# Merging the front stages of an eight-core decoder trunk, interleaving its projection with the convolution's transposes, and giving the first convolution tap to ScalarE

### What does this kernel compute?

```python
mod = cs @ ada_w[i] + ada_b[i]                  # cs = silu(c); [1024] x [1024, 6144], float32
sh1, sc1, g1, sh2, sc2, g2 = split(mod, 6)
h = rms_norm(x, norm_mix_g[i]) * (1 + sc1) + sh1
z, xbc, dt_raw, q, k, v = split(h @ w_in)       # z 2048 wide, xbc 3072 wide, dt 32 wide
xbc = silu(causal_depthwise_conv(xbc, conv_w, conv_b))     # 4 taps over time, per channel
xs, B, C = split(xbc, (2048, 2560))
dt = softplus(dt_raw + dt_bias)
...                                             # SSD scan, attention, FFN, a second layer
```

### What does the change do?

The stages `mod0`, `n0` and `z` become one. Only the first 8 of 24 blocks of 256 modulation columns (rows S1 and G1) are made ahead of the norm; the other 16 stand in the loop over the row tiles, which takes the 17 own tiles first. Each pass makes dt of a tile, its gate (own tiles) or a modulation block (the others), and transposes the tile two ahead. The modulation weights have three buffers of 1 MB, all loaded by SyncE, where there were four of 2 MB loaded by SyncE and ScalarE. Ln and Exp of the norm take two tiles at a time; VectorE copies the transposed tile, which ScalarE did.

In stage `x` the transposes of channel tile `ct - 2` stand between the pieces of tile `ct`, and so do their copies on ScalarE. The first tap with the bias is one ScalarE instruction; VectorE makes three. The four channel tiles of C (`ct` 20 to 23) take 5 of 8 pieces and 512 + 2048 rows of the convolution.

```diff
-            tensor_mod(pe, m0)
-            for t in range(32):
-                tensor_norm(pe, n0, "n0", t)
-            stage_end(pe, "n0")
...
+            def mod_product(c):
+                pe.wait_ge(*C.at("d_am%d" % (c % 3), 0, c))
+                if c >= 2:
+                    pe.wait_ge(*C.at("modev", 0, c - 2))
+                for k in range(8):
+                    mm = pe.matmul(fr.pm[c % 2][:, 0:256], csb[:, k, :], fr.wa[c % 3][:, k, :], start=(k == 0), stop=(k == 7))
+                mm.then_inc(*C.up("modmm", 0, c))
...
+            def gate(i):
+                t = fr_order[i]
+                for c4 in range(4):
+                    n = i * 4 + c4
+                    if n >= 2:
+                        pe.wait_ge(*C.at("zev", (n - 2) // 4, (n - 2) % 4))
...
+            for c in range(8):
+                mod_product(c)
+            turn(0)
+            turn(1)
+            pe.wait_ge(*C.at("d_Wz"))
+            for i in range(32):
+                mm = steps(i)
+                if i == 31:
+                    mm.then_inc(*C.up("dtmm"))
+                if i < NOT:
+                    gate(i)
+                else:
+                    mod_product(i - 9)
+                if i + 2 < 32:
+                    turn(i + 2)
+            mod_product(23)
...
+            for ct in range(24):
...
+                for tt in x_tts[ct]:
...
                     mm.then_inc(*C.up("xmm", n))
...
+                    if 0 <= ct - 2 < 20 and tt in x_turn[ct]:
+                        x_turned(ct - 2, x_turn[ct][tt])
```

ScalarE, in the merged front and in stage `x`:

```diff
+            for i in range(0, 32, 2):
+                if i + 4 < 32:
+                    square(i + 4)
+                    square(i + 5)
+                    rstd(i + 4)
+                for j in (i, i + 1):
+                    if j < NOT:
+                        gate_silu(j)
...
+            def x_first(ct, hv):
+                o, w = x_span(ct, hv)
+                act.wait_ge(*C.at("xev", x_n[(ct, hv * 4 + 3)]))
+                if ct >= 1:
+                    act.wait_ge(*C.at("xc", ct - 1, hv))
+                act.activation(xb.acc[hv][:, 0:w], xb.raw[ct % 2][:, 3 + o:3 + o + w], AF.Identity,
+                               scale=xb.cw[:, ct * 4 + 3:ct * 4 + 4], bias=xb.cbv[:, ct:ct + 1]).then_inc(*C.up("xa0", ct, hv))
...
+                    if tt == 4:
+                        if ct >= 1:
+                            x_silu(ct - 1, 0)
+                        x_first(ct, 0)
+                if ct >= 1:
+                    x_silu(ct - 1, 1)
+                x_first(ct, 1)
+            x_silu(23, 0)
+            x_silu(23, 1)
```

VectorE's taps, and the load of the gate's weights on GpSimd's queue:

```diff
-                    dve.tensor_scalar(a, rw[:, 3 + o:3 + o + 2048], xb.cw[:, ct * 4 + 3:ct * 4 + 4], xb.cbv[:, ct:ct + 1],
-                                      ALU.mult, ALU.add).then_inc(*C.up("xa", ct, hv, 0))
...
-            stage_end(pool, m0.st)
+            pool.wait_ge(*C.at("modmm", 0, 2))
             for i in range(4):
```

More of the change, by code:

```diff
@@ L26 @@
 SHARED = {
-    "product": "modmm zmm xmm qmm op fg fu fd cpa cpg taps cmm pm pq hkm bmm",
+    "product": "dtmm modmm zmm xmm qmm op fg fu fd cpa cpg taps cmm pm pq hkm bmm",
     "turned": "ntr xtr ytr attr",
-    "act_out": "zev xev qev_act stg hTc attT fs csg cu0 cuc est_act ynT",
+    "act_out": "zev xev xa0 qev_act stg hTc attT fs csg cu0 cuc est_act ynT",
     "act_stat": "sq lnv rstd al ar alh arh lmean lex2 lsq lln lrs",
@@ L324, in ffn_memory @@
             return f
-        m0 = mod_memory(0)
+        m0 = NS()
+        m0.modt = place("mod0", MOD_AT, [128, 6, D], F32)
+        m0.S1, m0.G1, m0.GA1, m0.S2, m0.G2, m0.GA2 = [m0.modt[:, j, :] for j in range(6)]
         es_dt = ExitStack()
@@ L331, in program @@
         hT = sb(es_h, "hT", [128, 8, TE], BF16)
-        es_z = ExitStack()
-        Wz = sb(es_z, "Wz", [128, 8, 2048], BF16)
-        Wdt = sb(es_z, "Wdt", [128, 8, 32], BF16)
+        fr_order = list(range(OT0, 32)) + list(range(OT0))
         with ExitStack() as es:
[L336 to L344, removed]
+            fr = NS()
+            fr.Wz = sb(es, "Wz", [128, 8, 2048], BF16)
+            fr.Wdt = sb(es, "Wdt", [128, 8, 32], BF16)
+            fr.wa = sbs(es, "adaw", 3, [128, 8, 256], F32)
+            fr.bt = sbs(es, "adab", 3, [128, 256], F32)
+            fr.gt = sb(es, "ngt", [128, 2, D], F32)
+            fr.xt = sbs(es, "xt", 4, [128, D], F32)
+            fr.hb = sbs(es, "n0hb", 4, [128, D], BF16)
+            fr.ss = sb(es, "n0ss", [128, 32, 4], F32)
+            fr.zst = sbs(es, "zst", 4, [128, 512], F32)
+            fr.dtb_b = sb(es, "dtb_b", [128, 32], F32)
+            fr.A_b = sb(es, "A_b", [128, 32], F32)
+            fr.pm = pss(es, "modps", 2, [128, 512], F32)
+            fr.pt = pss(es, "n0pt", 2, [128, 1024], BF16)
+            fr.pd = pss(es, "dtps", 2, [128, 512], F32)
+            fr.pz = pss(es, "zps", 2, [128, 512], F32)
         with ExitStack() as es:
@@ L504, in program, with x_span @@
         UCv = UC.rearrange("(c p) t -> p c t", p=128)
+        x_tts = [list(range(8)) if ct < 20 else list(range(3, 8)) for ct in range(24)]
+        x_n = {}
+        for ct in range(24):
+            for tt in x_tts[ct]:
+                x_n[(ct, tt)] = len(x_n)
+        x_turn = [{1: 0, 3: 1, 5: 2, 7: 3} if ct < 20 else {4: 0, 5: 1, 6: 2, 7: 3} for ct in range(24)]
+        def x_span(ct, hv):
+            return (1536, 512) if ct >= 20 and hv == 0 else (hv * 2048, 2048)
         q_pieces = [(0, 128)] + [(128 + i * 512, 512) for i in range(4)]
@@ L617, in sync_engine, with mod_load @@
-            for j in range(NOT):
-                sp.wait_ge(*C.at("zev", j, 3))
-                sp.dma_start(out=ZS[j * 128:(j + 1) * 128, :], in_=z.zst[j % 2]).then_inc(*C.dma("d_zs%d" % (j % 2), j))
+            def mod_load(c):
+                if c >= 3:
+                    sp.wait_ge(*C.at("modmm", 0, c - 3))
+                    sp.wait_ge(*C.at("modev", 0, c - 3))
+                sp.dma_start(out=fr.wa[c % 3], in_=wview(ada_w[0])[:, :, c * 256:(c + 1) * 256]).then_inc(*C.dma("d_am%d" % (c % 3), 0, c))
+                sp.dma_start(out=fr.bt[c % 3], in_=row(ada_b, 256, c * 256)).then_inc(*C.dma("d_am%d" % (c % 3), 0, c))
@@ new lines, in norm_load @@
+            def norm_load(i):
+                if i >= 4:
+                    sp.wait_ge(*C.at("hb", "n0", i - 4))
+                t = fr_order[i]
+                sp.dma_start(out=fr.xt[i % 4], in_=xe[t * 128:(t + 1) * 128, :]).then_inc(*C.dma("d_xt%d" % (i % 4), i))
+            for c in range(8):
+                mod_load(c)
+                if c == 2:
+                    sp.dma_start(out=fr.gt[:, 0, :], in_=row(nmg, D)).then_inc(*C.dma("d_modv", 0))
+                    sp.dma_start(out=fr.gt[:, 1, :], in_=row(nfg, D)).then_inc(*C.dma("d_modv", 0))
+                    sp.dma_start(out=fr.dtb_b, in_=row(dtb, 32)).then_inc(*C.dma("d_dtc"))
+                    sp.dma_start(out=fr.A_b, in_=row(alog, 32)).then_inc(*C.dma("d_dtc"))
@@ new lines, in sync_engine @@
+            for i in range(4):
+                norm_load(i)
+            for i in range(32):
+                if i + 4 < 32:
+                    norm_load(i + 4)
+                if 2 <= i < 2 + NOT:
+                    j = i - 2
+                    for c4 in range(4):
+                        sp.wait_ge(*C.at("zev", j, c4))
+                        sp.dma_start(out=ZS[j * 128:(j + 1) * 128, c4 * 512:(c4 + 1) * 512], in_=fr.zst[c4]).then_inc(*C.dma("d_zs%d" % c4, j))
+                if 14 <= i < 17:
+                    mod_load(i - 6)
+                elif i >= 19:
+                    mod_load(i - 8)
@@ L622, in sync_engine @@
             sp.dma_start(out=xb.cbv, in_=convb).then_inc(*C.dma("d_cwc"))
-            for ct in range(24):
-                if ct < 20:
-                    for q4 in range(4):
[L626 to L632, removed]
+            for ct in range(26):
+                if 16 <= ct - 1 < 24:
+                    o = x_span(ct - 1, 0)[0]
+                    sp.wait_ge(*C.at("xc", ct - 1, 1))
+                    sp.dma_start(out=BCF[(ct - 17) * 128:(ct - 16) * 128, o:TE],
+                                 in_=xb.xc[(ct - 1) % 2][:, o:TE]).then_inc(*C.dma("d_bc%d" % ((ct - 1) % 2), ct - 1))
+                if 0 <= ct - 2 < 20:
+                    for q4 in range(4):
+                        sp.wait_ge(*C.at("stg", ct - 2, q4))
+                        sp.dma_start(out=XSBv[:, q4 * 8:(q4 + 1) * 8, (ct - 2) * 128:(ct - 1) * 128],
+                                     in_=xb.stg[ct % 2][:, q4 * 8:(q4 + 1) * 8, :]).then_inc(*C.dma("d_xs%d" % (ct % 2), ct - 2))
             stage_end(sp, "x")
@@ L817, in tensor_engine @@
             pe.wait_ge(*C.at("d_identb"))
-            tensor_mod(pe, m0)
-            for t in range(32):
-                tensor_norm(pe, n0, "n0", t)
-            stage_end(pe, "n0")
[L822 to L827, removed]
+            pe.wait_ge(*C.at("csb", 0))
+            def mod_product(c):
[5 more added lines that the diff above has]
```

(176 more changed lines are left out.)

66 lines of the change are left out of this document (9 added, 57 removed).

### What does the profiler show before the change?

One profiled execution on the slowest core, in us unless ns is written; L12 is line 12 of the kernel. 1 busy time (PEld: TensorE's weight loads), 2 busy tenths in 40 slices (PEclk: granted clock), 3 DMA queues, 4 the chain that ended last, 5 costly groups with the idle time before them and its releaser, 6 DMA issues.

```text
span 5070.0 us, 58932 instructions; the slowest of 8 cores (5001.1 to 5070.0 us)
## 1 busy us (share of the span) xinstructions
PE 3819.4 (75%) x19886; PEld 1921.3 (38%) x19886; DVE 1929.3 (38%) x2197; ACT 1570.7 (31%) x2659; POOL 717.4 (14%) x494
## 2 busy tenths in 40 slices
PE   6287788699854444438888869799962997459998
PEld 2143444344312222224444434455631443125556
DVE  0304777421277777714555511222202100432222
ACT  0534555211212222214455410232203432224332
POOL 0500000000023333300000012211103000431111
PEclk9598888899866666665555579899985998779988
DMA  7623223344431121164232264611174004563110
GB/s 235 165 116 78 56 53 91 85 109 106 124 114 49 56 59 59 44 161 136 65 106 90 58 130 140 137 55 46 47 240 105 17 26 101 135 141 85 42 59 26
DMA packets 386993, 475.09 MB, mean 94 GB/s; under 512 B 235216, under 2 KB 293520, under 8 KB 377488
## 3 DMA queue, kind: packets, MB, share of 16 engines
q1 hardware_dynamic: 313664, 360.60, 23.0%
q0 software_dynamic: 60560, 85.56, 9.7%
q10 hardware_dynamic: 12480, 25.17, 1.6%
HBM read 399.74 MB, written 139.80 MB: 106 GB/s over the span
## 4 chain that ended last, share of the span: by engine, by line
PE 65%; DVE 11%; DMA 7%; issue 7%; ACT 6%; POOL 1%; SPq 1%; DVEq 0%; ACTq 0%; POOLq 0%
PE pff_u L1227 7%; PE pff_u L1232 7%; PE pff_u L1244 7%; PE pf2a_u L856 7%; PE p_s_u L1048 5%; PE pfc_u L1133 4%; PE pf2d_u L895 4%; PE modps_u L1183 3%; PE pf_u L1095 3%; PE p_o_u L1077 2%; PE pf2b_u L841 2%; PE pf2d_u L916 2%; PE pf2d_u L907 2%; DVE Mt_u L1743 2%; PE p_o_u L1073 1%
## 5 line engine op out<-in xcount | busy, mean ns | idle before, releaser
L1227 PE MATMUL pff_u<-hTf_u,Wg_u 128*128 128x384 bf16 (+1 forms) x2112 | 375.0, 323 | 3.0 <-ACT hTf_u L1594 3.0
L856 PE MATMUL pf2a_u<-hT_u,Wc_u 128*128 128x512 bf16 x1536 | 361.4, 399 | 18.4 <-DMA Wc_u<-hy_w_in 18.1
L1851 DVE TENSOR_TENSOR Pbl_u<-Ptl_u,Ep_u 128x512 bf16<-128x512 f32 x384 | 264.6, 692 | 272.4 <-ACT Ptl_u L1447 262.4
L1668 DVE SCALAR_TENSOR_TENSOR acc_u<-raw_u,cw_u,acc_u 128x2048 f32<-128x2048 f32 x144 | 338.6, 2351 | 15.3 <-DVE acc_u L1668 0.5
L1447 ACT ACTIVATE Ptl_u<-p_s_u 128x512 f32<-128x512 f32 (+1 forms) x400 | 232.5, 585 | 353.7 <-PE p_s_u L1048 311.4
L1048 PE MATMUL p_s_u<-Qp_u,Kp_u 64*128 64x128 bf16 (+4 forms) x1520 | 327.2, 339 | 19.7 <-DMA Qp_u<-Qd 19.7
L1244 PE MATMUL pff_u<-Wd_u,hid_u 128*128 128x512 bf16 x1452 | 336.3, 393 | 0.0
L2003 DVE TENSOR_TENSOR hid_u<-sgl_u,pff_u 128x384 bf16<-128x384 f32 (+1 forms) x264 | 137.2, 521 | 472.2 <-PE pff_u L1232 368.1
L2065 POOL TENSOR_TENSOR Dm_u<-tri_u,dtAall_u 128x512 f32<-128x512 f32 x136 | 184.2, 1360 | 755.4 <-PE p_seg_u L943 526.6
L943 PE MATMUL p_seg_u<-Dm_u,ustr_u 128*128 128x512 f32 x272 | 218.7, 910 | 94.6 <-ACT Lt_u L1373 84.8
L1232 PE MATMUL pff_u<-hTf_u,Wub_u 128*128 128x384 bf16 (+1 forms) x1536 | 270.7, 322 | 0.0
(11 more groups left out here) (246 smaller groups left out, 5551.8 us busy)
## 6 DMA issues: line engine op xcount, KB each, us to landing
xt_u<-xe SPq DMA_DIRECT2D x49, 512.0 KB, 6.3
adaw_u<-ada_w SPq DMA_DIRECT2D x12, 2048.0 KB, 10.8
adaw_u<-ada_w ACTq DMA_DIRECT2D x12, 2048.0 KB, 10.9
XSB<-stg_u SPq DMA_DIRECT2D x80, 256.0 KB, 3.1
xsb_u<-XSB SPq DMA_DIRECT2D x32, 640.0 KB, 6.4
ZS<-zst_u SPq DMA_DIRECT2D x17, 1024.0 KB, 3.9
ztl_u<-ZS SPq DMA_DIRECT2D x17, 1024.0 KB, 7.2
X<-xn_u POOLq DMA_DIRECT2D x33, 512.0 KB, 5.5
```

The source lines that it names most:

```text
L856: mm = pe.matmul(xb.pf[n % 5], xb.W[cbk % 2][:, k, ci * 128:(ci + 1) * 128], hT[:, k, tt * 512:(tt + 1) * 512], start=(k == 0), stop=(k == 7))
L1227: mm = pe.matmul(pg[:, 0:N], f.Wg[:, k, ft * 128:(ft + 1) * 128], f.hT[:, k, 0:N], start=(k == 0), stop=(k == 7))
L1668: dve.scalar_tensor_tensor(a, rw[:, kk + o:kk + o + 2048], xb.cw[:, ct * 4 + kk:ct * 4 + kk + 1], a, ALU.mult, ALU.add).then_inc(*C.up("xa ...
L1851: m = dve.tensor_tensor(Pb.rearrange("p (b i) -> p b i", b=2), Pt.rearrange("p (b i) -> p b i", b=2), grow(E[g], 1, [128, 2, 256]), ALU.mult)
```

### How long did it take before?

| What | us |
|---|---|
| Median of 2 timed runs | 5039.77 |
| The profiled execution's own time | 5071.57 |
| Span of its slowest core (core 5) | 5070.0 |
| PE, DVE, ACT, POOL busy in the span | 3819.4, 1929.3, 1570.7, 717.4 |
| Stage `mod0` (0 to about 129 us): chain of waits holds a DMA of `adaw_u` 35.54, then PE L1183 | 84.59 |
| Stage `n0` | about 129 to 273 |
| Stage `z` | about 273 to 403 |
| Stage `x` | about 403 to 951 |
| ACT L1293, the plain eviction 128x512 to `raw`, mean | 0.587 |
| ACT L1561, the square of a row tile 128x1024, mean | 1.059 |
| ACT_TABLE_LOAD, each (3 of them ahead of the q projection) | 1.283 |
| PE L869, 16 transposes of `xc` in the timeline at 559.76 and at 562.35 | 1.05 and 1.93 |

### Faster or slower?

The kernel now needs 3.1% less time.

The changed kernel took 4891.45 us in the median of 11 runs, against 5045.91 us in the median of 10 for the kernel before. Some executions of both kernels, with one die at a lower clock, are left out of the comparison; the seven of the changed kernel that count lie between 4870.66 and 4908.43 us with a median of 4884.13, the six of the kernel before have one of 5041.11. The ratio is 0.9691, with a 95% interval of 0.9668 to 0.9713. The profiled execution took 4881.73 us.

What follows compares the result with a forecast made beforehand. Stage x was to be bound by its busiest engine, ACT, and the front by weight loads and ACT's work between silus. 5040 less 123 (stage x) and 25 (front) gave about 4890 us, range 4845 to 4945.

Steps and rivals of the forecast that it cites:

- The chain opens and the busiest engine sets the pace: Stage x: transposes of the tile two back between projection pieces end the serial chain; ACT, busiest, then sets about 17.4 us.
- 22.75 us a tile before: Stage x of the kernel before: time per channel tile of projection, silu and transposes in turn.
- the sum: Whole kernel: 5040 less 123 for stage x and 25 for the front, about 4890 us.
- ScalarE's pace: Stage x, per channel tile: evictions 5.1, silus 3.8, copies 4.05, two first taps 1.9 each; 16.8 us, with waits 17.4.
- The stage was forecast at 425 us: Stage x: twenty tiles 348 us, tiles 20 and 21 25, tiles 22 and 23 18, first weights 12, tail 22; before 548.
- the last tiles: End of stage x: channel tiles 22 and 23 were to take 18 us together.
- The front was forecast to give 25 us: Work ahead of stage x: about 378 us instead of 403, so 25 less.
- The mechanism of the gate passes: Front, 17 gate passes: ACT's squares, Ln, Exp and two table loads between silus, two PSUM buffers; about 20 us a pair, 170 us.
- the start of the loop: Front: 8 MB of modulation weights, then the gate's weights, hold the loop back until about 88 us.
- the 15 passes left with dt's end: End of the front: 15 passes loading 1.5 MB each at some 7.5 us, 112 us, plus 8 for dt's end.

### Why was the prediction right, and where its steps missed?

The forecast was 4890 us, 3% faster; 4891.45 was measured in the median of all runs and 4884.13 in that of the runs compared, ratio 0.9691. **The main cause is the order of the work in the convolution's stage, stage x.** It fell from 547 to 405 us (medians of the cores), out of a gain of 157 in the whole. Putting the transposes of the channel tile two back between the pieces of the projection opened a chain that ran in series. With the old order put back, but the first tap on ScalarE and C shortened, the stage took 545 us and the kernel 5015.48 in the median. In the new order the tap on ScalarE is worth about 27 us of the stage and the short C 11 to 15; the new order without these two was not run. With only this stage changed and the old front kept, the kernel took 4884.77 us in the median, ratio 0.9675.

- **"The chain opens and the busiest engine sets the pace" was right.** ScalarE, the engine that was named, works almost without a pause in the middle of the stage; with the tap put back on VectorE, VectorE does, at 17.25 us a tile. But ScalarE leads by little: TensorE's own work is 15.60 of the 15.88 us, and where the granted clock was 0.81 TensorE set the pace, at 18.90 us. No run separates the two. The chain was forecast from 22.75 us a tile before; that is every other tile, and the mean is 22.2, which changes nothing in the sum, as it starts from the stage's length.
- **ScalarE's pace was mis-sized.** I added the means of its 16 instructions a tile to 16.8 us, added 0.6 for waits, and had 17.4. It was 15.88, although the first tap took 2.10 us and not 1.9. The step that failed is adding means: back to back, ScalarE's instructions overlap in the record. Two silus take 3.71 us in the timeline before, not 2 x 1.907; an eviction pair 1.25 in the timeline after, not 2 x 0.686.

```profile
557.60 3.71 ACT L1302 ACTIVATE xc_u<-acc_u 128x2048 bf16<-128x2048 f32 x2
```

The Trainium skill, "ScalarE: Activation LUTs", section "What ACT_TABLE_LOAD costs", says that back-to-back ACTIVATEs overlap by about 93 ns; by that page the sum of this trace's means, 17.2 us less 16 x 0.093, would be 15.7 us as an estimate, and the trace agrees (15.88).
- **The stage was forecast at 425 us and took 405 in the median, 391 on the two cores with an undisturbed clock.** The pace is 30 us of this (20 tiles at 1.5 us less). Against it stood two things: a term that was too small, as the last tiles cost 11.55 us each and not 9, since each half has one accumulator that goes in series through first tap, taps and silu; and one that was left out, as on six of eight cores the granted clock held at 0.81 over the first 80 to 110 us, which cost 12 to 20 us.
- **The front was forecast to give 25 us; it gave 16 in the median of the cores and 8 on the slowest, and in the end about 4.** The mechanism of the gate passes was right: squares, Ln, Exp and two table loads stand between silus with two PSUM banks of slack, 19.2 us a pair where I had about 20. With the table changes taken away (Exp for Silu) the pair took 15.54 us, the front ended 37 us earlier (of which about 30 are clear of the differences between executions), and the kernel took 4837.47 us. What missed is the start of the loop: forecast for 88 us, it came at about 105 on the slowest core, because the last load that modulation waited for took 29.2 us (55.0 to 84.2), while the gate's weights were on their way in the same DMA engines (share 0.90 from 42 to 91 us), and then the first norm tiles still had to go through ACT, VectorE, GpSimd and PE in turn (91 to 105 us). The terms behind it nearly cancel: on that core the gate passes took 179 us and not 170, as PE waited 10.0 and 7.9 us in the last two pairs, and the 15 passes left with dt's end took 111 and not 120. The rest was given back in stage x by the clock: behind the old front that stage took 395 us, behind the merged one 405.
- **The two errors of the sum cancel**: the stage gave 142 instead of 123, the front 4 to 16 instead of 25. The total was met more closely than its parts, and that is luck.
- **The clock.** From about 410 to 480 or 503 us six cores show 0.81 of 2.4 GHz with PE at work without a pause, a value between the two levels, 1.2 and 2.4 GHz. The front ahead of it had ended with float32 matmuls at 0.71 to 0.81 on these cores, followed by about 18 us of rest. The Trainium skill, "TensorE: Matmul & The Clock Gate", section "Part 1: The HAM clock gate (the "warmup" mystery)", tells of a peak-current limit that takes a die to 13/16, 0.8125, of its clock. The value agrees with this trace; that it takes the whole die doesn't, as cores 4 and 5 stood at 1.00 while cores 6 and 7 of the same die stood at 0.81. The trigger isn't settled: with PE filled by extra matmuls at the end of the front, and also with the table loads gone and idle spells left in those passes, no core showed it in stage x.

### What carries over to other kernels?

When no engine of a stage is over 80% busy and the chain of waits walks through the same three engines for each tile, look for a consumer that can stand one tile further back: here putting the old order back cost 131 of the 157 us gained, while taking work off the second busiest engine was worth nothing in the old order and about 27 us in the new one. A pace is read from the start-to-start distances of a timeline, not from a sum of mean durations. Before two stages are merged, count the changes of ScalarE's function table that the merging makes in each pass, and look at how many buffers stand between them and PE: taking 19 loads out of this kernel shortened its front by about 30 us.

### What did the runs show of the hardware that was not expected?

- A load of ScalarE's table took 1.283 us, and two of them in a row with Ln and Exp between put 2.65 us between variance and silu (3.36 against 0.71 us in the two timelines); no further gap is seen behind them. The Trainium skill, "ScalarE: Activation LUTs", section "What ACT_TABLE_LOAD costs", states 1283 ns and a drain of about 1380 more for a switch. The first number agrees; the second is not seen here, where ScalarE had only two instructions of 0.2 us in flight.
- The granted clock of cores of one die can differ for 70 us and more under the same load: 0.81 on six cores and 1.00 on two, and the stage's length with it, 404 to 412 us against 391 and 392. The cores that shared the 0.81 were whole pairs (0 and 1, 2 and 3, 4 and 5, 6 and 7) in each of the four kernels that showed it.
- An ACT instruction over 128x2048 float32 with a scale and a bias from memory took 2.10 us, against 1.92 for silu over the same shape, to which the kernel gives no scale or bias and which writes bf16. Which of these makes the difference wasn't tried.
